# A conformer-like decoder layer: the next x tile staged in the mixer's buffers, its load and the output store on GpSimd's queue

### What does this kernel compute?

```python
def rmsnorm(x, g):
    return x * lax.rsqrt(jnp.mean(x * x, axis=-1, keepdims=True) + EPS) * g

def swiglu(x, w_gate, w_up, w_down):
    return (silu(x @ w_gate) * (x @ w_up)) @ w_down

# x: (8, 4096, 1024) float32; D_FF = 2816
h = x
h = h + 0.5 * swiglu(rmsnorm(h, ffn1_norm), *ffn1)
z = rmsnorm(h, mix_norm) @ w_in                     # 7 parts of 1024
a_val, a_gate, b_B, b_C, b_x, g_a, g_b = split(z)
a = causal_depthwise_conv(a_val * sigmoid(a_gate), a_dw_w) + a_dw_b   # 31 taps
y_a = silu(layernorm(a, a_ln_g, a_ln_b)) @ a_w_out
y_b = (b_B * causal_depthwise_conv(b_C * b_x, b_conv_w)) @ b_w_out    # 3 taps
h = h + (sigmoid(g_a) * y_a + sigmoid(g_b) * y_b) @ w_o
h = h + 0.5 * swiglu(rmsnorm(h, ffn2_norm), *ffn2)
return rmsnorm(h, final_norm)
```

### What does the change do?

The x of tile i+1 is loaded into `aact` and `mm`, two bfloat16 buffers of the mixer's last part, read through float32 views, in two DMAs of 1 MB. They are issued on GpSimd's queue just before m1 of tile i. The first FFN reads x there and writes its residual sum into `hT`. The output store goes to GpSimd's queue too. x of tile 0 is loaded as before; that of tile 1 is no longer loaded at the start into `hT`. After the final norm the side stream has one empty unit instead of three, and eight of its units instead of five are held back until m1 has ended. In `norm_stats` and `normalize` only the lists of buffers for the waits change.

```diff
@@ _body @@
         self.load_x(0)
-        if nt > 1:
-            self.load_x(1)
         for _ in self.gen_ffn(0, self.b_h[0], 1):
             pass
         self.mixer_norm(self.b_h[0])
-        HOLD = 5
+        HOLD = 8
         for i in range(nt):
             h = self.b_h[i % 2]
-            nb = (34 if i >= 1 else 0) + (31 if i + 1 < nt else 0)
+            if i + 1 < nt:
+                self.load_x_staged(i + 1)
+            nb = (32 if i >= 1 else 0) + (31 if i + 1 < nt else 0)
             gb = self.gen_side(i) if nb else None
             self.merge(self.gen_m1(i, h), 40, gb, max(nb - HOLD, 0), delay_b=1, stop_b=max(nb - HOLD, 0))
@@ gen_side @@
             yield from self.gen_ffn(i - 1, hp, 2)
             self.final_store(i - 1, hp)
-            if i + 1 < self.nt:
-                self.load_x(i + 1)
-            yield
-            yield
             yield
         if i + 1 < self.nt:
-            yield from self.gen_ffn(i + 1, self.b_h[(i + 1) % 2], 1)
+            views, _, _ = self.x_staging()
+            yield from self.gen_ffn(i + 1, self.b_h[(i + 1) % 2], 1, xin=views)
@@ load_x @@
-        self.tr.dma("sp", "xld%d" % p, self.b_h[p][0], self.b_xsrc, self.hT[p][:, :, :], src,
+        self.tr.dma("sp", "xld2", self.b_h[p][0], self.b_xsrc, self.hT[p][:, :, :], src,
                     extra_writes=self.b_h[p][1:])
+
+    def x_staging(self):
+        a = self.aact[:].rearrange("p k t -> p (k t)").bitcast(F32)
+        m = self.mm[:].rearrange("p k t -> p (k t)").bitcast(F32)
+        views = []
+        for k in range(KC):
+            t, bufs = (a, self.b_aact) if k < 4 else (m, self.b_mm)
+            kk = k % 4
+            views.append(View(t[:, kk * T:(kk + 1) * T], [bufs[2 * kk], bufs[2 * kk + 1]]))
+        return views, a, m
+
+    def load_x_staged(self, i):
+        _, a, m = self.x_staging()
+        xs = self.xT.rearrange("(k p) t -> p k t", p=128)
+        self.tr.dma("pool", "xld0", self.b_aact[0], self.b_xsrc, a.rearrange("p (k t) -> p k t", k=4),
+                    xs[:, 0:4, i * T:(i + 1) * T], extra_writes=self.b_aact[1:])
+        self.tr.dma("pool", "xld1", self.b_mm[0], self.b_xsrc, m.rearrange("p (k t) -> p k t", k=4),
+                    xs[:, 4:8, i * T:(i + 1) * T], extra_writes=self.b_mm[1:])
@@ gen_ffn @@
-        rstd = self.norm_stats(h, self.b_rstdF)
-        self.normalize(h, u, vcol, rstd)
+        src = xin if xin is not None else h
+        rstd = self.norm_stats(src, self.b_rstdF)
+        self.normalize(src, u, vcol, rstd)
...
-                out=h[d].ap, in0=psd.ap, scalar=0.5, in1=h[d].ap, op0=ALU.mult, op1=ALU.add),
-                reads=[psd, h[d]], writes=[h[d]])
+                out=h[d].ap, in0=psd.ap, scalar=0.5, in1=src[d].ap, op0=ALU.mult, op1=ALU.add),
+                reads=[psd] + vb(src[d]), writes=[h[d]])
@@ final_store @@
-        self.tr.dma("sp", "ost%d" % p, self.b_out, self.b_act[0], dst,
+        self.tr.dma("pool", "ost%d" % p, self.b_out, self.b_act[0], dst,
                     stg.rearrange("p (k t) -> p k t", k=KC), extra_reads=self.b_act[1:2 * KC])
```

More of the change, by code:

```diff
@@ L140, in __init__, with vb @@
         self.gen = 0
+class View:
+    __slots__ = ("ap", "bufs")
+    def __init__(self, ap, bufs):
+        self.ap = ap
+        self.bufs = bufs
+def vb(x):
+    return list(x.bufs) if isinstance(x, View) else [x]
 class Tracker:
@@ L314, in build @@
             semnames = ["pe", "act", "dve", "pool"] + ["slot%d" % i for i in range(NSLOT)] + \
-                       ["cast%d" % i for i in range(NCAST)] + ["xld0", "xld1", "ost0", "ost1", "misc"]
+                       ["cast%d" % i for i in range(NCAST)] + ["xld0", "xld1", "xld2", "ost0", "ost1", "misc"]
             sems = {k: st.enter_context(nc.semaphore(k)) for k in semnames}
@@ L572, in norm_stats @@
             tr.op("act", lambda E, k=k, sq=sq: E.activation(out=sq.ap, in_=h[k].ap, func=AF.Square),
-                  reads=[h[k]], writes=[sq])
+                  reads=vb(h[k]), writes=[sq])
             tr.op("pe", lambda E, k=k, sq=sq: E.matmul(ps.ap, lhsT=self.ones[:], rhs=sq.ap,
@@ L588, in normalize @@
                 out=u[k].ap, in0=h[k].ap, scalar=self.vecs[:, vcol + k:vcol + k + 1], in1=rstd.ap,
-                op0=ALU.mult, op1=ALU.mult), reads=[h[k], rstd, self.b_vecs], writes=[u[k]])
+                op0=ALU.mult, op1=ALU.mult), reads=vb(h[k]) + [rstd, self.b_vecs], writes=[u[k]])
     def mixer_norm(self, h):
@@ L593, in mixer_norm, with gen_ffn @@
         self.normalize(h, self.b_uM, V_MIX, rstd)
-    def gen_ffn(self, tile, h, which):
+    def gen_ffn(self, tile, h, which, xin=None):
         tr = self.tr
```

### What does the profiler show before the change?

How to read it: one execution, slowest core, us unless ns; L and a number is a source line. 1 busy time by engine, 2 the same in 40 slices (tenths; PEclk the granted TensorE clock), 3 DMA queues, 4 the chain that set the end, 5 groups by cost and what they waited for, 6 DMA issues and landing times.

```text
span 3992.2 us, 42846 instructions; the slowest of 8 cores (3969.1 to 3992.2 us)
## 1 busy us (share of the span) xinstructions
PE 3241.0 (81%) x13952; PEld 1387.6 (35%) x13952; DVE 2444.1 (61%) x3756; ACT 766.9 (19%) x1311; POOL 30.2 (1%) x62
## 2 busy tenths in 40 slices
PE   0465768897988969897888969898888969888797
PEld 0121223343433424333333424333333424333333
DVE  0002767476846767477755767477655868389732
ACT  0001111311222121221222121221212121221211
POOL 0000000000000000000000000000000000000000
PEclk9987889998989979999899989899899979989899
DMA  9999999335333444334333444334433444332432
GB/s 127 159 157 154 159 163 190 116 123 157 117 131 116 144 136 153 118 122 152 125 127 117 146 140 146 117 119 145 140 121 121 149 129 144 127 116 96 131 131 96
DMA packets 92169, 536.74 MB, mean 134 GB/s; under 512 B 8624, under 2 KB 8752, under 8 KB 43568
## 3 DMA queue, kind: packets, MB, share of 16 engines
q1 hardware_dynamic: 83600, 478.41, 38.1%
q0 software_dynamic: 8352, 55.58, 11.5%
HBM read 572.76 MB, written 72.35 MB: 162 GB/s over the span
## 4 chain that ended last, share of the span: by engine, by line
PE 67%; DMA 9%; DVE 9%; issue 5%; another core or an unknown queue 5%; ACT 4%; DVEq 0%; ACTq 0%; SPq 0%
PE ps L353 67%; DMA wslot<-wbf 6%; DMA hT<-xT 3%; DVE rstdF L353 2%; DVE fp L353 2%; ACT sq L353 1%; DVE acc L353 1%; ACT L353 1%; DVE act L353 1%; DVE lnr L353 1%; DVE uM L353 1%; ACT fp L353 1%; DVE rstdM L353 1%; ACT aact L353 0%
## 5 line engine op out<-in xcount | busy, mean ns | idle before, releaser
L353 PE MATMUL ps<-uF,wslot 128*128 128x512 bf16 x5632 | 1322.7, 394 | 264.5 <-DMA wslot<-wbf 143.1
L353 DVE SCALAR_TENSOR_TENSOR acc<-abuf,vecs_sb,acc 128x512 f32<-128x512 f32 x1856 | 1259.7, 743 | 0.0
L353 PEld LDWEIGHTS ps<-uF,wslot 128*128 128x128 bf16 x5632 | 561.3, 100 | 1013.8 <-issue 400.8
L353 PE MATMUL ps<-uM,wslot 128*128 128x512 bf16 x3584 | 815.4, 386 | 36.9 <-DMA wslot<-wbf 26.4
L353 PE MATMUL ps<-act,wslot 128*128 128x512 bf16 x2816 | 637.8, 388 | 57.7 <-DMA wslot<-wbf 50.9
L353 ACT ACTIVATE fp<-ps 128x512 f32<-128x512 f32 x512 | 305.8, 597 | 1557.5 <-PE ps L353 1469.8
L353 PEld LDWEIGHTS ps<-uM,wslot 128*128 128x128 bf16 x3584 | 355.0, 99 | 479.2 <-issue 72.5
L353 PEld LDWEIGHTS ps<-act,wslot 128*128 128x128 bf16 x2816 | 280.0, 100 | 409.7 <-issue 93.3
L353 DVE TENSOR_TENSOR act<-fp,ps 128x512 bf16<-128x512 f32 x352 | 235.3, 681 | 301.9 <-PE ps L353 297.3
L353 DVE SCALAR_TENSOR_TENSOR hT<-ps,hT 128x512 f32<-128x512 f32 x192 | 128.2, 686 | 312.4 <-PE ps L353 312.4
L353 PE MATMUL ps<-sq,ones 128*128 128x512 bf16 x256 | 106.5, 435 | 260.4 <-ACT sq L353 250.8
(11 more groups left out here) (42 smaller groups left out, 1087.1 us busy)
## 6 DMA issues: line engine op xcount, KB each, us to landing
wslot<-wbf SPq DMA_DIRECT2D x336, 1024.0 KB, 4.9
wslot<-wbf SPq DMA_DIRECT2D x128, 704.0 KB, 4.1
wbf<-wpack POOLq DMA_DIRECT2D x42, 1024.0 KB, 49.9
hT<-xT SPq DMA_DIRECT2D x8, 2048.0 KB, 19.3
outT<-act SPq DMA_DIRECT2D x8, 2048.0 KB, 10.0
wbf<-wpack POOLq DMA_DIRECT2D x16, 704.0 KB, 37.9
vecs_sb<-vecs SPq DMA_DIRECT2D x1, 228.0 KB, 3.1
```

The source lines that it names most:

```text
L353: ins = getattr(E, meth)(*a, **kw)
```

### How long did it take before?

| quantity | value |
|---|---|
| time, two runs | 3988.41 us and 4503.14 us |
| the profiled execution's own time | 3993.78 us |
| its span on the slowest core | 3992.2 us |
| spans of all cores | 3969.1 to 3992.2 us |
| granted TensorE clock, mean of the cores | 0.910 to 0.915 |
| TensorE matmul busy | 3241.0 us (81%), 13952 matmuls |
| VectorE busy | 2444.1 us (61%) |
| ScalarE busy | 766.9 us (19%) |
| GpSimd busy | 30.2 us (1%) |
| x loads | 8, 2048 KB each, median 19.3 us from issue to landing |
| output stores | 8, 2048 KB each, median 10.0 us |
| ScalarE waiting for x before squaring it | 134.7 us in 6 waits |

### Did it help?

New time over old: 1.039, so slower.

The changed kernel is slower: its time is 1.039 times that of the kernel before, 95% interval 1.035 to 1.043. Its profiled execution has a span of 4135.9 us, against 3992.2 us: 143.7 us more. The forecast was 3990 us, with a range of 3910 to 4095 us. In some executions of every kernel here the cores of one die show a lower granted clock and end later, up to 4537.0 us in the changed kernel, and the ratios compare executions without that.

What follows compares the result with a forecast made beforehand. Limits: weight casts in the first tile's mixer, later TensorE except where it waits for x. Sum: 3990 + 145 (late x) - 145 (no x waits) - 5 (SyncE's queue) + 5 (eight held groups) = 3990 us, range 3910 to 4095.

Steps and rivals of the forecast that it cites:

- this mechanism: Tile 0: x of tile 1 waits behind all 58 casts on GpSimd's queue; casts end near 600, x lands near 610.
- The way it named for a slower end: Tile 0: if the casts don't speed up in the stall, x lands near 700 and the time is 4085 us.
- The term for tile 0: Cost of the late x of tile 1: the work of 390 to 696 ends near 840 instead of 696, +145 us.
- then follows the work of 390 to 696, of which VectorE alone has 219 us: Tile 0, after x lands near 610: this work, timed in us in the kernel before, ends near 840 instead of 696.
- The term for holding eight groups: After the mixer's first part, eight down groups instead of five cost +5 us, where VectorE limits, in first and last tile.
- The gain term: Tiles 2 to 7 no longer wait for x and the norms can overlap: 24 us a tile, six times, -145 us.
- The 5 us for SyncE's queue: Slab loads no longer stand behind the store and the x load on SyncE's queue: -5 us.

### Why was the prediction wrong?

**The main cause.** The forecast was 3990 us, a loss and a gain of 145 us each that cancel; the profiled execution took 4135.9 us, against 3992.2. The load of x of tile 1 was moved from the start of the kernel to GpSimd's queue, behind 58 casts of the weights that GpSimd issues in order, at most four in flight. The last cast is issued at 588.7 us and x is there at 613 us; from 309 to 613 us TensorE, VectorE and ScalarE do nothing but a few instructions. With that one load put back at the start the kernel took 3959.0 us in place of 4135.9: 176.9 us. With that load alone moved in the kernel before, the LayerNorm of tile 0 came 159.0 us later. The prediction had this mechanism: it said that x would wait for all casts, that the casts would speed up when the slab loads stop (58.6% of the DMA engines before, 99.6% after, x with them), and that x would land near 610 us. All three came true, the last partly by luck: the sum gave the casts 176 us of the DMA engines from 400 us on, 20 us for filling the slots and 10 us for x; from 400 on no slab load ran, and the casts with x took 213 us. The start of the stop was missed. The first FFN of tile 0 ends 76 us earlier without a second x loaded ahead of the slabs, and the stop begins that much earlier; with x put back at the start it ended late again. The way it named for a slower end, x at 700 us because the casts don't speed up, is not what happened.

The Trainium skill, "DMA: Bandwidth & Descriptors", section "Issuing engines are not separate DMA queues", says that DMAs started by ScalarE, SyncE or GpSimd run on the same 16 DMA engines and interleave. The trace agrees: when SyncE's slab loads stopped, the casts took up their share. What costs 177 us is the place behind the casts and their waits in GpSimd's own order: the load is issued at 589 us.

**The term for tile 0 was too small: 145 us, measured 180.6.** The step that failed is "then follows the work of 390 to 696, of which VectorE alone has 219 us": it gave 230 us from the landing of x to the end of that work, and it took 264, from 613 to 877 us. VectorE's 219 us came out as they were (219.1 busy from 613 to 881 us), and it sets the pace for 196 us, of which it is busy for 192. But before that stand 27 us with a norm, VectorE busy for 14. After it TensorE does the eight down groups that were held, 173 matmuls in 39.0 us, with little from VectorE beside them. So VectorE is idle for some 45 of the 264 us, for which the sum had 11. With five groups held the same tile is 21.4 us shorter.

**The term for holding eight groups was 5 us; measured 86 to 107.** This is the step that took the time out of the range. The change keeps eight down groups of the side stream's FFN, in place of five, until the mixer's first part has ended. The prediction said that it would cost a little where VectorE is the limit, in the first and the last tile. With five held again, and nothing else different, the changed kernel took 4029.2 us in place of 4135.9; with the early load as well, 3872.9 in place of 3959.0. It costs 12 us in every steady tile, at which the prediction had put nothing. The side stream that runs beside the mixer's first part then has 55 units for 40 of the mixer's, not 58. In the stretch after, TensorE waits longer for VectorE's gate times up products (23.4 us against 3.9 between 1000 and 3300 us), and between the final norm and the next first norm it has 8 matmuls instead of 39, so the wait for the norms stands bare (28.6 us more over the same time). The busy share of VectorE, 59% over the span, hides this: in the second FFN's stretch it is 136 of 176 us, and the growing waits for its products point to the order of its work. The kernel before, with eight held and nothing else different, lost only 5.3 us a tile (6.5 by the median core): there the waits for VectorE's products grow too (to 17.2 us), those for the norms do not. That holding costs, how much, and which waits grow is shown; that the ratio of the units rather than the place at which they fall brings these waits is an argument that no run separates.

**The gain term was somewhat large: 24 us a tile, measured 21.2 at most.** With x early and five held, the six tiles take 127.3 us less than before on the slowest cores, against the 145 us of the forecast; the median core gains 112.1 us, 18.7 a tile. TensorE's wait for the squares of the norms, which stood behind x, fell from 136.7 to 25.6 us between 1000 and 3300 us. So the waits for x were worth about what their place on the chain says (18.86 us of DMA there), and the overlap of the two norms added two microseconds or nothing. What the two empty units and the store's queue have in this gain no run separates. In the changed kernel only 9.2 us a tile of it show (slowest cores), because the held groups take 12 back.

**The 5 us for SyncE's queue were not seen.** Between 1000 and 3300 us neither kernel's list of TensorE's waits has one for a slab DMA, so a queue with less in it could give nothing there.

**The sum, by measured terms:** 3992.2 - 119.3 (staging with early x and five held, the stores on GpSimd's queue and one empty unit for three with it) + 156.3 (the late x) + 106.7 (eight held, with the late x) = 4135.9 us. The forecast of no change rested on one loss and one gain that cancelled. These two missed by 11 and some 30 us (of the 180.6 us in tile 0, 21.4 go with the holding), and the loss booked as 5 us missed by 102: without that miss the time would have been near 4034 us, inside the range.

### What carries over to other kernels?

A load moved to another engine's queue inherits every wait that stands before it in that engine's program: look at the time of the last issue of what is ahead, and at whether the first use comes before it, most of all in the prologue. When a stop is removed from an interleaved loop, set the interleave again: with x of tile 1 loaded early the change is worth 2.8% with five held units and 0.7% with eight; other numbers were not tried. Work held out of an overlapped stretch should be charged in every iteration (here three groups of 4.9 us cost 12 us a tile) until a trace shows a cover for it, however slack the other engine looks on average.

### What was not expected of the hardware?

The casts are held back by the slab loads beside them: with the slab loads stopped, a 1 MB cast took 38.1 us from issue to landing, with them 51.8 us, and the share of the DMA engines of the software queue, GpSimd's, rose from 58.6% to 99.6%. In the steady tiles a 1 MB x load on the same queue landed in 8 to 10 us.

The x of tile 1, loaded ahead of the first slabs on SyncE's queue in the kernel before, held them up: in the first 392 us TensorE waited 137.8 us for them, the longest time 68.9 us, in the changed kernel 64.1 us in 309 us, the longest 6.6, and the reciprocal of the first mixer norm came at 292.7 us in place of 368.7. With the load of x put back at the start, and nothing else, it came at 364.3 us again, with one wait of 73.3 us for a slab. In the changed kernel the stop swallows this. Whether a load of x between the two places would keep both was not tried.

In the stop of 304 us the granted clock was 0.51, its 1.2 GHz level nearly throughout, and in the 13.4 us between the two norms, with 8 matmuls, it was 0.50 too; with 39 matmuls in 14.8 us it was 0.85. The Trainium skill, "TensorE: Matmul & The Clock Gate", section "What's actually happening", has 1.2 GHz for an idle TensorE, and the trace agrees.
